# Splitting the compression's first weights and laying its first rows apart during the attention ahead of it, and the GELU product ahead of the turned rows

## The edit

In three parts. The attention's buffer is given up in the allocator before the attention's block, and the compression's buffers are laid over it, so that the first weights' halves lie where the recurrence's states were. During the attention ScalarE makes the high parts of the first weights at units 9, 12, 15 and 18 and VectorE the low parts one unit later; GpSimd lays the first three entries of rows apart at units 17, 19 and 21. In the compression these operations are gone from the lists. The product of the GELU (x times its sigmoid) moves on VectorE in front of the low parts of that quarter's turned rows, in all eight stretches.

```diff
+            att_scope.close()
+            cmp_scope = ExitStack()
+            NQ = 3
+            QW = 4 * (P + SEQ // CST + 2) + 4
+            FTS = cmp_scope.enter_context(nc.sbuf_tensor(f"FTS_{l}", [P, 2 * NQ * QW], F32R))
+            RT = cmp_scope.enter_context(nc.sbuf_tensor(f"RT_{l}", [P, SLOT + 1024 - 2 * NQ * QW], F32))
+            W1S = cmp_scope.enter_context(nc.sbuf_tensor(f"W1S_{l}", [P, 2 * SLOT], F32R, side="right"))
...
+            SPLITS = (9, 12, 15, 18)
+            APART = (17, 19, 21)
...
-            cut = cutter(R1, 1568)
-            rawT = [cut(512) for _ in range(3)]
+            cut, cut2 = cutter(R1, R_HI + 4 * HD), cutter(RT, SLOT - 2 * NQ * QW)
+            rawT = [cut(512), cut2(512), cut2(512)]
...
@@ attention, ScalarE, after the exponentials of unit n
+                        if n in SPLITS:
+                            if n == SPLITS[0]:
+                                act.wait_ge(sem("w1_loaded"), 16)
+                                act.wait_ge(sem("p_hg_stored"), 16)
+                            split_weights_hi(act, 0, SPLITS.index(n))
@@ attention, VectorE, at the end of unit n
+                        if n - 1 in SPLITS:
+                            split_weights_lo(dve, SPLITS.index(n - 1))
@@ attention, GpSimd, after the scaling of unit n
+                        if n in APART:
+                            rows_apart(pool, entries(0)[APART.index(n)])
@@ compression, GpSimd
-                    for e in entries(0):
-                        rows_apart(e)
@@ compression, ScalarE
-                    act.wait_ge(sem("w1_loaded"), 16)
-                    for i, e in enumerate(entries(0)):
-                        if i in (0, 2):
-                            split_weights_hi(act, 0, i // 2)
+                    for e in entries(0):
                         keep_hi(e)
-                    split_weights_hi(act, 0, 2)
...
-                            if g == 1 and i == 0:
-                                split_weights_hi(act, 0, 3)
@@ compression, VectorE
-                    for i, e in enumerate(entries(0)):
-                        if i in (0, 2):
-                            split_weights_lo(i // 2)
+                    for e in entries(0):
                         keep_lo(e)
...
                     for g in range(NCQ):
-                        if g == 2:
-                            split_weights_lo(3)
-                        for i, e in enumerate(entries(g) if g else ()):
+                        w, q = g // 4 - 1, g % 4
+
+                        if q == 2 and w >= 0:
+                            gelu_product(dve, w)
+                        for e in entries(g) if g else ():
                             keep_lo(e)
-                            if g == 1 and i == 0:
-                                split_weights_lo(2)
-                        w, q = g // 4 - 1, g % 4
                         if q == 0 and w >= 0:
                             if CU[w][1] == 0:
                                 keep_bias(w)
                             gelu_argument(dve, w)
-                        if q == 2 and w >= 0:
-                            gelu_product(dve, w)
```

More of the change, by code:

```diff
@@ L940, in layer @@
             R2 = att_scope.enter_context(nc.sbuf_tensor(f"R2_{l}", [P, R2_N], F32))
+            att_scope.close()
[5 more added lines that the diff above has]
+            W1S = cmp_scope.enter_context(nc.sbuf_tensor(f"W1S_{l}", [P, 2 * SLOT], F32R, side="right"))
+            W1H, W1L = (W1S[:, x * SLOT:(x + 1) * SLOT].rearrange("p (s c n) -> p s c n", s=2, c=8) for x in range(2))
             W1R = RAW[:, 0:SLOT].rearrange("p (s c n) -> p s c n", s=2, c=8)
@@ L1111, in raw_count @@
                 return sum(48 if RU[x][1] == 0 else 256 for x in range(i % NRAW, i + 1, NRAW))
+            assert QW == 4 * WIDE + 4
+            FTH, FTL = ([FTS[:, (2 * i + x) * QW:(2 * i + x + 1) * QW] for i in range(NQ)] for x in range(2))
+            NCQ = 4 * len(CU)
+            TE = []
+            for w in range(len(CU)):
+                wide = CU[w][1] == 0
+                for q in range(4):
+                    if wide and q % 2 == 0:
+                        TE.append((w, q, True))
+                    TE.append((w, q, False))
@@ new lines, in layer, with entries, ends, rows_apart @@
+            NEED = [TE.index((g // 4, g % 4, False)) + 1 for g in range(NCQ)]
+            RAW_OF = [5 * CU[w][0] + (0 if prompt else 1 + CU[w][1]) for w, q, prompt in TE]
+            RAW_DONE = [max(e for e in range(len(TE)) if RAW_OF[e] == i) + 1 for i in range(len(RU))]
+            AHEAD = 2
+            def entries(g):
+                def ends(g):
+                    return NEED[min(g + (AHEAD if g else 1), NCQ - 1)]
+                return range(ends(g - 1) if g else 0, ends(g))
+            def rows_apart(pool, e):
+                w, q, prompt = TE[e]
+                i = RAW_OF[e]
+                pool.wait_ge(sem(f"raw_loaded{i % NRAW}"), raw_count(i))
+                if e >= 3:
+                    pool.wait_ge(sem("ct_done"), e - 2)
+                r = 2 * NEXT if prompt else P
+                dst = rawT[e % 3][0:r].rearrange("p (x y b d) -> p x y b d", x=2, y=2, b=2)
+                for x in range(2):
+                    if prompt:
+                        d, j, g = dst[:, x], 2 * (q + x), 0
+                    else:
+                        d, j, g = dst[:, :, x], 2 * q, x
+                    ins = pool.tensor_copy(d, raw[i % NRAW][0:r, g, j:j + 2].rearrange("p b (v d) -> p v b d", v=NKV))
+                ins.then_inc(sem("raw_apart"), 1)
@@ new lines, in split_weights_hi, with split_weights_lo @@
+            def split_weights_hi(act, k, q):
+                c = slice(q, None, 4)
+                if k:
+                    act.wait_ge(sem("q_done"), 12 + q + 1)
+                    act.wait_ge(sem("w1_loaded"), 16 * 5)
+                act.activation(W1H[:, :, c], W1R[:, :, c], ACT.Copy).then_inc(sem("w1_hi"), 1)
+            def split_weights_lo(dve, q):
+                c = slice(q, None, 4)
+                dve.wait_ge(sem("w1_hi"), q + 1)
+                dve.tensor_tensor(W1L[:, :, c], W1R[:, :, c], W1H[:, :, c].bitcast(F32), ALU.subtract
+                                  ).then_inc(sem("w1_lo"), 1)
@@ L1804, in _ @@
                 def _(pool):
[L1805 to L1820, removed]
-                    for e in entries(0):
-                        rows_apart(e)
                     for g in range(NCQ):
                         for e in entries(g + 1) if g + 1 < NCQ else ():
-                            rows_apart(e)
+                            rows_apart(pool, e)
                         if 13 <= g < 17:
@@ L1953, in _ @@
                             prompt_values((25, 27, 29, 30).index(g))
[L1954 to L1959, removed]
                 @block.scalar
@@ L2032, in _ @@
                 def _(dve):
[L2033 to L2037, removed]
                     def keep_lo(e):
```

## The program it belongs to

```python
def compress(rows, pos_emb, w1, b1, w2):
    B, L, hk, d = rows.shape
    ch = rows.reshape(B, L // CMP_STRIDE, CMP_STRIDE, hk, d)
    blk = jnp.concatenate([ch[:, :-1], ch[:, 1:]], axis=2) + pos_emb[None, None, :, None, :]
    flat = jnp.moveaxis(blk, 2, 3).reshape(B, -1, hk, CMP_BLOCK * d)
    return jax.nn.gelu(flat @ w1 + b1) @ w2
...
        kc = rms_norm(compress(k_cmp, cmp_pos[0], cmp_w1[0], cmp_b1[0], cmp_w2[0]), kn_cmp)
        vc = compress(v_cmp, cmp_pos[1], cmp_w1[1], cmp_b1[1], cmp_w2[1])
```

## Where the time went without the edit

| | |
|---|---|
| median of three runs | 1941.49 us |
| the profiled execution's own time / its span | 1943.22 us / 1941.3 us |
| busy share of the span: TensorE matmuls, VectorE, ScalarE, GpSimd | 96%, 58%, 41%, 34% |
| mean granted TensorE clock; in 310 to 315, 315 to 320, 320 to 325, 325 to 330 us | 0.985; 1.00, 0.80, 0.86, 1.00 |
| the same hand-over in the second layer, 1275 to 1280, 1280 to 1285 us | 0.71, 0.95 |
| high part of a quarter of the first weights, ScalarE, L1959, median of 16 | 1.049 us |
| low part of the same on VectorE, L2036, median of 8 | 1.284 us |
| low part of the same on GpSimd (second weights), L1830, median of 8 | 2.396 us |
| TensorE's waits in L1841 (turned rows) for GpSimd, both layers | 6.8 us in 8 waits |
| TensorE's waits in L1700 (output product) for the GELU product | 4.7 us in 2 waits |

### Its profile

How to read it: one execution, slowest core, us unless ns; L and a number is a source line. 1 busy time by engine, 2 the same in 40 slices (tenths; PEclk the granted TensorE clock), 3 DMA queues, 4 the chain that set the end, 5 groups by cost and what they waited for, 6 DMA issues and landing times. The chain is left out here.

```text
span 1941.3 us, 37768 instructions
## 1 busy us (share of the span) xinstructions
PE 1863.6 (96%) x15441; PEld 1718.2 (89%) x15441; DVE 1132.9 (58%) x1847; ACT 786.6 (41%) x1543; POOL 665.1 (34%) x452
## 2 busy tenths in 40 slices
PE   6999899999899999999999999999989999999999
PEld 6988667997799999999999875689968999999998
DVE  5588776555445554555538878755554455545554
ACT  4564465444433131313146635745444422323131
POOL 1433555320233333333323334544103333333331
PEclk8999999999999999999999998999999999999999
DMA  5221522335322222222222224232462222222221
GB/s 163 88 67 44 174 69 67 79 94 175 101 87 88 85 68 87 88 88 84 69 80 71 72 69 140 63 87 73 131 173 68 87 87 86 71 85 87 88 83 54
DMA packets 196056, 175.68 MB, mean 90 GB/s; under 512 B 11388, under 2 KB 189358, under 8 KB 195758
## 3 DMA queue, kind: packets, MB, share of 16 engines
q1 hardware_dynamic: 195778, 173.25, 29.3%
q10 hardware_dynamic: 108, 0.03, 0.0%
HBM read 162.63 MB, written 10.62 MB: 89 GB/s over the span
## 5 line engine op out<-in xcount | busy, mean ns | idle before, releaser
L389 POOL TENSOR_TENSOR WX<-RAW,WX 128x2048 fp32r<-128x2048 f32 (+1 forms) x46 | 210.8, 4583 | 355.5 <-ACT WX L385 355.5
L2685 DVE TENSOR_TENSOR sq<-sq 128x288 f32<-128x288 f32 x128 | 156.6, 1228 | 198.2 <-ACT sq L2650 198.2
L389 POOL TENSOR_TENSOR m_wl<-RAW,m_wh 128x2048 fp32r<-128x2048 f32 x36 | 165.1, 4585 | 311.7 <-ACT m_wh L385 311.7
L399 PE MATMUL bank<-UH,m_wh 128*128 128x288 f32 x640 | 188.9, 295 | 0.0
L401 PE MATMUL bank<-UH,m_wl 128*128 128x288 f32 x640 | 188.7, 295 | 0.0
L400 PE MATMUL bank<-UL,m_wh 128*128 128x288 f32 x640 | 188.6, 295 | 0.0
L399 PE MATMUL bank<-UH,WX 128*128 128x288 f32 x576 | 170.5, 296 | 0.0
L401 PE MATMUL bank<-UH,WX 128*128 128x288 f32 x576 | 170.3, 296 | 0.0
L400 PE MATMUL bank<-UL,WX 128*128 128x288 f32 x576 | 170.2, 295 | 0.0
L2704 DVE TENSOR_TENSOR OT<-bank,rstd 128x288 f32<-128x288 f32 x128 | 58.2, 455 | 186.1 <-PE bank L401 186.1
L2707 DVE TENSOR_TENSOR XT<-XT,OT 128x288 f32<-128x288 f32 x128 | 157.0, 1227 | 4.4
(11 more groups left out here) (398 smaller groups left out, 5314.2 us busy)
## 6 DMA issues: line engine op xcount, KB each, us to landing
RAW<-in_w_up SPq DMA_DIRECT2D x32, 1024.0 KB, 5.3
RAW<-in_w_down SPq DMA_DIRECT2D x32, 1024.0 KB, 4.9
RAW<-in_w_in SPq DMA_DIRECT2D x20, 1024.0 KB, 5.2
R<-in_cache_nsa_kv SPq DMA_DIRECT2D x128, 64.0 KB
HT<-in_cache_nsa_kv SPq DMA_DIRECT2D x128, 64.0 KB, 2.7
RAW<-in_w_in SPq DMA_DIRECT2D x8, 792.0 KB, 4.5
R<-in_cache_nsa_kv SPq DMA_DIRECT2D x48, 128.0 KB, 2.4
out<-R SPq DMA_DIRECT2D x10, 512.0 KB, 5.0
```

The lines of the kernel that those rows point to most:

```text
L389: eng.tensor_tensor(S.granule(S.wl, i, w), S.granule(S.raw, i, w), S.granule(S.wh, i, w).bitcast(F32), ALU.subtract).then_inc(sem(S.name + ...
L399: pe.matmul(out, wh[:, c, cols], ah[:, c, n], start=(c == 0), stop=False)
L2685: dve.tensor_tensor(relu[n % 4], relu[n % 4], relu[n % 4], ALU.mult).then_inc(sem("relu_squared"), 1)
```

## On the chip

Run time stayed within half a per cent, down by 0.42%.

The kernel after takes 1934.99 us (median of 8 runs, 1933.97 to 1939.94) where the kernel before took 1943.38 us (8 runs, 1940.63 to 1948.56). The ratio is 0.9958, with a 95% interval of 0.9944 to 0.9971, so the change is worth 5.6 to 10.9 us. Single runs of one kernel spread over some 6 to 8 us here, which the text comes back to.

The account below looks back on a forecast made before the run. TensorE, busy 96% of the span, was taken to bound the kernel. Per layer 1.45 + 0.5 + 2.0 - 0.3 = 3.65 us, for two layers 7.3, so 1941.5 - 7.3 = 1934.2 us, between 1930.5 and 1939.0.

Parts of the forecast that it names:

- The GELU's wait: Compression, each layer: TensorE stands 2.28 us until VectorE, busy with turned rows, makes the GELU product; moving it first gains 2.0.
- the crowded splits: Splits of the second weights in the compression, where a little of the 2.28 us gain was expected to come back.
- The hand-over: From the prompt's attention to the compression, each layer: copies and splits done ahead bring the first hidden product 1.45 us earlier.
- the 0.5 us that denser work was to give back from the clock: Hand-over, granted clock 0.80 then 0.86 at 315 to 325 us: denser work may recover some, counted as 0.5 us per layer.
- the 0.3 us charged to the attention: Attention, each layer: cost of four moved ScalarE copies (1.05 us each) and four VectorE subtractions (about 1.28), charged 0.3 us.
- The attention's slack: Attention loop, 2.25 us period: ScalarE idles 0.50 and 0.23, VectorE 0.56; with double score banks, most of a delay is absorbed.
- The strongest rival: Attention loop without slack: eight inserted operations delay it fully, 5.5 us against 3.95 gained per layer, 1944.6 us; slower by over 0.2%: 0.07.

## Looking back

### Why the prediction came out right in time, and which of its steps missed

The forecast was 1934.2 us, 7.3 us under before, and 1934.99 us was measured, with a ratio worth 5.6 to 10.9 us. The main cause is the place of the GELU product in VectorE's list: TensorE had stood still for it for 2.3 to 2.4 us a layer, and with it in front of the turned rows that wait is gone. With that alone moved, the kernel took 1936.78 us against 1941.33 us, ratio 0.9980 (0.9970 to 0.9989), 3.9 us; with the weights' splits and the rows' copies alone moved into the attention, 1939.31 us, ratio 0.9994 (0.9986 to 1.0003), 1.2 us. The whole change timed a second time had 0.9972 (0.9959 to 0.9985), 5.4 us, beside the 5.1 us of the two parts. The first comparison gave 8.2 us by its ratio; part of that may be chance, as its one profile after is 2.9 us shorter than the one before in stages that the change doesn't touch.

**The GELU's wait: right in mechanism, with terms left out.** The forecast took TensorE's stand of 2.28 us for the product as gone and 0.3 as lost again at the crowded splits, 2.0 us a layer. The wait is gone in every kernel with the new order: the matmul behind it starts 2.35 and 2.52 us earlier in the two layers. Two things behind it were missed, and they nearly cancel. Behind the wait the kernel before runs 3.4 us at half clock (the granted clock is the third figure from the end):

```profile
382.80:386.20 3.40, 3.40 (x19) 3.25 (x16) 3.29 (x5) 2.09 (x5) 3.40 (x6) 0.50 0.00 0
```

A profile in which that stretch was missing, with the wait still there, was 1.49 us shorter at that place. And TensorE, now early, waits 1.3 us more for VectorE's and GpSimd's work on the next rows (2.3 us in place of 1.0) and loses some 0.5 us in smaller gaps: from the wait to 18 us behind it the net is 2.0 and 2.3 us. Another 0.5 us a layer comes later, from small waits at the next two output products; with the product moved in the one stretch with the long wait alone it is not there. Together this is 2.5 and 2.7 us a layer by the traces, where the forecast had 2.0; the timed 3.9 us a run are 2.0 a layer, with an interval of 1.0 to 2.9 that holds both.

**The hand-over: the terms that failed are the 0.5 us that denser work was to give back from the clock, and the 0.3 us charged to the attention.** The forecast had the first hidden product 1.45 us earlier. That was fair: against the attention's last matmul it came 0.88 to 1.59 us earlier in the six hand-overs (two layers of three profiles) with the work moved. But the half-clock stretch did not shrink by more than chance. It lasted 0, 3.4 or 6.8 us in these six, 4.6 in the mean, and 3.4 or 6.8 us in the eight hand-overs with the work at its old place, 5.1 in the mean. The first quarter behind the first product was 0.1 us shorter in the mean of the six than in that of the eight, where 0.5 had been counted. The profile after shows how far one pair can mislead: its first layer had 6.8 us at half clock where the one before had 3.4, and its first quarter was 0.77 us longer.

The gaps that the change leaves in the hand-over, the largest about 1 us, in which all engines meet, are the likely reason that the stretch stays. With that and two smaller ones filled by transposes that nobody reads, the stretch was absent in both layers of the one profile, the clock stayed at 1.00, and the time was 1930.55 us, ratio 0.9943 (0.9922 to 0.9965) to the kernel before, in six runs. The Trainium skill, page "TensorE: Matmul & The Clock Gate", section "What's actually happening", has the clock at either 1.2 or 2.4 GHz by how busy the engine has been lately, and the moment of the switch varying from run to run. The traces agree, with a granted clock of 0.50 or 1.00 and nothing between, and 0, 3.4 or 6.8 us at half clock for the same code.

**The attention's slack: right in kind, half the size.** The forecast charged 0.3 us a layer for eight inserted operations of 9.3 us. With them made in the attention and again in the compression, the attention was 0.57 and 0.55 us longer and the time 1.0003 of before. Idle time of 0.5 us in each period was read as free, but VectorE's subtraction (median 1.40 us there, 1.28 in the compression) is longer than the gap and pushes the maxima back, and one exponential waited 0.96 and another 1.01 us for them. TensorE then loses 0.3 us at one unit, where its next transposes wait for VectorE's copy of the turned probabilities, which stands behind those maxima in VectorE's list.

**The strongest rival did not come.** It was that the attention has no slack and each inserted operation delays it in full, 5.5 us a layer and 1944.6 us in all; the attention grew by 0.55 to 0.66 us a layer.

In sum the forecast had 1.65 us a layer for the hand-over and 2.0 for the GELU; the timed parts are 0.6 and 2.0 (intervals of -0.3 to 1.4 and 1.0 to 2.9), and the traces have about 0.9 (1.3 for the first product, 0.1 to 0.2 behind it, less 0.6 in the attention) and 2.6. That the time came within 0.8 us of the forecast is luck: the two parts add to 5.1 us where 7.3 were forecast, and the first comparison gave 3 us more than the parts, a difference that the intervals allow and no single cause is shown for.

A possible further reason for the new waits shows in rows of VectorE and GpSimd, first two of the kernel before, then two of the kernel after:

```profile
363.88 0.42 DVE L2100 TENSOR_TENSOR R<-R 128x256 f32<-128x256 f32 x1
375.83 2.17 DVE L2100 TENSOR_TENSOR R<-R 128x256 f32<-128x256 f32 x1
```

```profile
381.84 2.41 POOL L1857 TENSOR_TENSOR W1S<-RAW,W1S 128x1024 fp32r<-128x1024 f32 x1 [2.88 <-ACT W1S L1174]
382.35 2.17 DVE L2106 TENSOR_TENSOR R<-R 128x256 f32<-128x256 f32 x1
```

VectorE's addition over 128x256 takes 0.42 us alone, and 2.17 us while GpSimd subtracts the second weights for 2.4 us. The Trainium skill, page "GPSIMD Engine Reference", section "1. Specifications", names SBUF interfaces shared with VectorE and contention for VectorE's instructions with two SBUF inputs. These rows agree with it. That this sharing sets the new waits was not tried by a run.

### What to carry to other kernels

Order an engine's list by who waits for the result. The GELU's sigmoid was there at 377.2 us and its product was made only at 381.5 us; taking the product first earned 3.9 us, and moving eleven operations a layer across a block 1.2 us. When a wait of TensorE is taken away, price it as the wait, plus the clock that falls behind it, less the waits that TensorE meets next because it is early. Work that is taken out of a hand-over between blocks has to be paid where it goes: here the first product came about 1.3 us earlier and the attention took 0.6 us longer, and the half-clock stretch came all the same in five of six hand-overs.

Don't judge a change of this size by one profile beside another. Set the start of each matmul against the start of the same one, stage by stage, and let many timed runs decide the total.

### What the runs showed of the hardware

- A stand of TensorE of about 2.3 us was followed by 3.4 us at half clock in 5 of 6 cases (three profiles with the wait, two layers each), and never in the 10 cases without the wait. The one case without the stretch was 1.49 us shorter at that place.
- A hand-over in which TensorE idles about 1.0, 0.7 and 0.5 us had a half-clock stretch in 5 of 6 cases, of 3.4 or 6.8 us; with longer waits in it (up to 1.7 us), in 8 of 8; with the gaps filled, in neither of two.
- The time at half clock within one profiled execution was between 27.3 us (gaps filled) and 56.6 us (the profile of before), and profiles differ by up to 6.3 us in stages whose code is the same. Over 35 timed runs of the kernel before, the time and the granted clock go together with a correlation of -0.79, which is more than half of the variation between single runs.
- A VectorE instruction with two SBUF inputs that takes 0.42 us alone took 2.17 us beside a GpSimd subtraction of 2.4 us.
